# Three light query pieces placed ahead of the first heavy tile in a weight stream

**Trace summary.** The page is one execution under the profiler, slowest core; times in us unless marked ns, Lnnn a source line. Parts: engine busy times, 40 slices in busy tenths (PEclk is TensorE's granted clock), DMA queues, the critical chain, the costliest instruction groups (busy, mean ns, idle before and its releaser), DMA issues.

```text
span 784.8 us, 10093 instructions; the slowest of 8 cores (781.3 to 784.8 us)
## 1 busy us (share of the span) xinstructions
PE 551.7 (70%) x4383; PEld 348.8 (44%) x4383; DVE 333.0 (42%) x513; ACT 171.1 (22%) x236; POOL 82.2 (10%) x84
## 2 busy tenths in 40 slices
PE   3599999999899999999996656566642432222333
PEld 2478787876568787877761201002210100000102
DVE  5934573535545664744450100001427534443333
ACT  3532331341425634322332000001111000000001
POOL 1200000000000000000000000000053623223230
PEclk9699999999999999999996855656555555555555
DMA  8999999999999999999999999999999999999995
GB/s 255 340 299 342 345 347 340 327 345 346 340 332 343 342 345 342 323 348 340 343 329 340 345 344 345 331 343 341 343 332 338 343 345 342 331 339 337 345 330 184
DMA packets 36827, 261.15 MB, mean 333 GB/s; under 512 B 4224, under 2 KB 4356, under 8 KB 5552
## 3 DMA queue, kind: packets, MB, share of 16 engines
q1 hardware_dynamic: 26784, 191.77, 71.9%
q0 software_dynamic: 9664, 68.21, 25.4%
q10 hardware_dynamic: 336, 0.54, 0.4%
HBM read 260.24 MB, written 0.26 MB: 332 GB/s over the span
## 4 chain that ended last, share of the span: by engine, by line
DMA 47%; PE 42%; DVE 6%; issue 3%; ACT 1%; POOL 1%; DVEq 0%
PE bank L346 24%; DMA ring_sb<-peer_u,expert_sb 12%; PE bank L387 10%; DMA ring_sb<-peer_v,expert_sb 9%; DMA ring_sb<-w_wo 7%; DMA ring_sb<-w_bn 3%; DMA ring_sb<-w_bs 3%; DMA ring_sb<-w_wqb 3%; DMA ring_sb<-w_b 3%; DMA ring_sb<-w_v 3%; DMA ring_sb<-w_x 2%; PE bank L363 1%; DMA tok_sb<-x 1%; PE bank L742 1%; PE bank L426 1%
## 5 line engine op out<-in xcount | busy, mean ns | idle before, releaser
L1089 DVE TENSOR_TENSOR ring_lo_sb<-ring_sb,w_hi_sb 128x2048 fp32r<-128x2048 f32 x44 | 100.8, 2290 | 158.1 <-ACT w_hi_sb L822 157.8
L742 PE MATMUL bank<-ring_sb,pick_sb 128*32 128x256 f32 x496 | 58.2, 617 | 129.4 <-DMA ring_sb<-peer_v,expert_sb 98.3
L822 ACT ACTIVATE w_hi_sb<-ring_sb 128x2048 fp32r<-128x2048 f32 x44 | 84.0, 1910 | 171.5 <-DMA ring_sb<-w_x 78.0
L1482 DVE CUSTOM_DVE_ANT_0 ring_sb<-ring_sb,kT_sb 128x2048 f32<-128x2048 f32 x32 | 73.3, 2292 | 112.1 <-DMA ring_sb<-peer_u,expert_sb 112.1
L387 PE MATMUL bank<-ring_sb,late_sb 128*32 128x512 f32 (+1 forms) x512 | 82.1, 772 | 51.7 <-DMA ring_sb<-w_wo 17.7
L742 PEld LDWEIGHTS bank<-ring_sb,pick_sb 128*32 128x32 f32 x496 | 18.8, 155 | 168.6 <-DMA ring_sb<-peer_v,expert_sb 140.2
L346 PEld LDWEIGHTS bank<-h_hi_sb,w_hi_sb 128*128 128x128 f32 x576 | 71.0, 190 | 32.0 <-issue 26.0
L346 PE MATMUL bank<-h_hi_sb,w_hi_sb 128*128 128x256 f32 x576 | 78.3, 289 | 3.9 <-ACT w_hi_sb L822 3.1
L346 PE MATMUL bank<-h_lo_sb,w_hi_sb 128*128 128x256 f32 x576 | 75.0, 283 | 0.0
L346 PE MATMUL bank<-h_hi_sb,ring_lo_sb 128*128 128x256 f32 x576 | 74.9, 283 | 0.0
L346 PEld LDWEIGHTS bank<-h_lo_sb,w_hi_sb 128*128 128x128 f32 x576 | 71.7, 192 | 0.0
(11 more groups left out here) (262 smaller groups left out, 481.9 us busy)
## 6 DMA issues: line engine op xcount, KB each, us to landing
ring_sb<-w_mg SPq DMA_DIRECT2D x32, 1024.0 KB, 16.6
ring_sb<-w_q SPq DMA_DIRECT2D x16, 1024.0 KB, 10.9
ring_sb<-w_z SPq DMA_DIRECT2D x16, 1024.0 KB, 16.2
ring_sb<-w_x SPq DMA_DIRECT2D x16, 1024.0 KB, 15.5
ring_sb<-w_bn SPq DMA_DIRECT2D x16, 1024.0 KB, 21.6
ring_sb<-w_bs SPq DMA_DIRECT2D x16, 1024.0 KB, 25.8
ring_sb<-w_wo SPq DMA_DIRECT2D x16, 1024.0 KB, 25.7
ring_sb<-w_v SPq DMA_DIRECT2D x8, 1024.0 KB, 22.0
```

What stands on the lines that cost most here:

```text
L742: mm = pe.matmul(bank[h][j * OWN:(j + 1) * OWN, 0:S].rearrange("p (q c) -> p q c", q=2), pick[:, (e % 4) * OWN:(e % 4 + 1) * OWN], by_bloc ...
L822: return act.activation(out, x, ACT.Copy)
L1089: v.tensor_tensor(lo_ap(n), slot_ap(n), hi_of(m).bitcast(F32), ALU.subtract).then_inc(lo_ready, 1)
L1482: v.tensor_tensor_reduce(out=slot_ap(n), in0=slot_ap(n), in1=h_rep, scale=1.0, scalar=0.0, op0=ALU.mult, op1=ALU.add, accum_out=dot[:, e:e ...
```

**Starting point.**

| | us |
|---|---|
| median of 3 runs | 793.32 (792.4 to 793.41) |
| profiled execution, its own time | 786.76 |
| span of its slowest core, number 3 | 784.8 |
| spans of all cores | 781.3 to 784.8 |

**Task.**

```python
h = rmsnorm(x, attn_norm[l])
proj = h @ w_in[l]
q, kv, nsa_g, z, xbc, dt, merge_g = split_columns(proj, IN_SIZES)
o_nsa = native_sparse_attention(q, kv, nsa_g, ...)
o_ssm = mamba2_mixer(z, xbc, dt, ...)
g = jax.nn.sigmoid(merge_g.reshape(B, S, 2, D) + gate_bias[l])
merged = g[:, :, 0] * (o_nsa @ w_branch_nsa[l]) + g[:, :, 1] * (o_ssm @ w_branch_ssm[l])
x = x + merged @ w_out[l]
x = x + peer_ffn(rmsnorm(x, ffn_norm[l]), ...)
```

**Modification.** The list of pieces is put in another order; nothing else in the program differs. The first three q pieces stand right behind `small`, and the other 13 q pieces and the first four z pieces are spread between the 12 heavy tiles, where 16 q pieces and four z pieces were. The list begins small, cmpk, q, cmpk, q, q, cmpk, q, q before, and small, q, q, q, cmpk, q, cmpk, q, cmpk after.

```diff
+AT_ONCE = 3
...
-    first = spread_over(of("cmpk", 4) + of("cmpv", 4) + of("slck", 4), of("q") + of("z")[:4]) + of("w1", 4)
+    first = spread_over(of("cmpk", 4) + of("cmpv", 4) + of("slck", 4), of("q")[AT_ONCE:] + of("z")[:4]) + of("w1", 4)
...
-    return [("small", 0)] + first + second + bn[AFTER_X:] + of("bs") + of("wo") + of("wqa", 8) + of("wqb", 8)
+    return [("small", 0)] + of("q")[:AT_ONCE] + first + second + bn[AFTER_X:] + of("bs") + of("wo") + of("wqa", 8) + of("wqb", 8)
```

**Outcome.** New time over old: 1.0051, so slower.

The changed kernel takes 797.11 us (median of 21 runs, 795.66 to 802.08), the kernel before 793.91 us (median of 21 runs, 790.42 to 817.1). The ratio is 1.0051, with a 95% interval of 1.0036 to 1.0065: slower by 3 to 4 us. Medians are given over all runs of a kernel, while ratios leave out the few runs in which a whole die was disturbed. The profiled execution took 796.45 us.

What follows compares the result with a forecast made beforehand. The prediction took weight transfers by the DMA engines to pace the kernel. A closed gap gains 2.2 us, running dry loses about 1.5, net 0.7 us gained: 792.6 us, between 790.8 and 794.6.

Steps and rivals of the forecast that it cites:

- a gap in the transfers that would close: In 40 to 54 us, 289 GB/s against 342 after, 2.2 us lost; closing from the second refill, up to 2.2 us less.
- a first heavy tile that lands later and lets the DMA engines run dry: DMA engines dry from about 39.5 us plus a restart of some 2 us, losing about 1.5 us once.
- The late landing and its path: Tile lands about 29 us, ScalarE's split ends near 31, h moves back about 3.3, small piece ends near 39, not 35.6.
- The three further slots: Ring of nine slots: three further slots released within about 3 us of the small piece, a light piece taking TensorE about 1.
- TensorE being 3.3 us later costs nothing by itself, since it waits for transfers further on: TensorE's late start after the small piece: no cost of its own, because later it waits for transfers.

**Why the prediction was wrong.**

The forecast was 792.6 us (790.8 to 794.6), most likely no change. Measured were 797.11 us against 793.91 us, a ratio of 1.0051 (1.0036 to 1.0065).

The forecast added up two things: a gap in the transfers that would close (2.2 us gained), and a first heavy tile that lands later and lets the DMA engines run dry (1.5 us lost). It had no term for the clock.

The main cause is a pair of cores at a lower granted clock together with the late landing of the first heavy tile. In all 21 runs of the changed kernel cores 6 and 7 were at 0.734 to 0.754, where the usual is near 0.78, and such a pair set the time in each. The tile had moved from second to fifth place in the stream and landed at 28.8 us; ScalarE waited 7.56 us for it ahead of the copies of h, and TensorE freed its first slot of the ring 4.5 us later than before (mean of the cores: 38.2 us in place of 33.6). On three further chips the clocks of all runs of both kernels are known. Their medians in us, over the runs that the ratios count:

| | before, same chip | without a pair | with a pair |
|---|---|---|---|
| changed kernel | 800.16 | 799.9 (2 runs) | 808.9 (6) |
| changed kernel, another chip | 800.59 | 802.28 (1) | 808.2 (4) |
| changed order, split moved behind the copies of h: early start | 800.16 | 799.0 (2) | 803.4 (5) |
| changed order, tile's transfer issued second: early start | 799.41 | 800.8 (3) | 802.5 (7) |
| changed start, but 20 light pieces between the tiles: late start | 800.59 | 800.34 (1) | 802.66 (1) |
| old order, fewer light pieces between the tiles: early start | 800.59 | 799.6 (8) | 805.3 (2) |
| old order, ScalarE's split held back: late start | 799.41 | 803.9 (4) | none |

With a pair the changed kernel is 7.6 to 8.7 us above the kernel before, and 5.5 of the 8.7 us are gone when the split no longer holds up h. Without a pair it is within 2 us of the kernel before, by three runs.

Which edit brings the pair can be counted too. On those chips, runs in which TensorE used the three q pieces ahead of the first heavy tile had a pair in 23 of 32 cases; all others, with the kernel before among them (0 of 40), in 2 of 54. A late start without the three q pieces had none in 4, fewer light pieces without them 2 in 10. By these counts it is the three q pieces at the front of TensorE's own order, and neither the late landing nor the density alone, that brings the pair; why the clock answers to them is not shown.

Point by point:

- The old gap in the transfers was read rightly on the core that the forecast looked at: 289 GB/s in 40 to 54 us, 2.2 us lost. But this core, number 3, had freed its first slot last of all eight. In 30 to 60 us it moved 317 GB/s, the eight cores 329 in the mean, so that only 1.1 us could be gained on a usual core.
- The late landing and its path were forecast rightly on this core, to 0.3 us: landing 28.8 for about 29, slot free at 38.86 for about 39. The other cores had started earlier, and their mean delay was 4.5 us in place of 3.3.
- The term of the sum that was mis-sized is the one for the transfers: "lose about 1.5 us once", for a net gain of 0.7 us. No row gives the times that it was made of (dry from 39.5 us, a restart of 2 us). The three further slots came as forecast, by 42.36 us, but core 3 lost 3.5 us between 30 and 54 us where it had lost 2.2, and the eight cores lost 2.4 us in 30 to 60 us where they had lost 1.1: in place of 0.7 us gained, 1.3 us lost. The cores at the usual clock show it on the further chips, with mean spans of 796.2 and 796.3 us against 794.9 and 795.4 before.
- The step that failed outright is "TensorE being 3.3 us later costs nothing by itself, since it waits for transfers further on". That was read with every core at the usual clock. On cores 6 and 7 of the changed kernel TensorE was busy 60.00 of 60 us in every stretch from 60 to 420 us, freed slots late, and core 7 had transfers at 315 and 321 GB/s in 240 to 360 us where 341 and 339 stood before. Their spans were 792.8 and 793.5 us against 784.5 to 788.1 on the other six. With a pair, the late start costs about 5 us, as the table shows.
- The other half of the new order, 17 light pieces between 12 heavy tiles in place of 20, costs nothing in the median on its own: with this alone and an early start the kernel took 800.11 us against 800.81 (ratio 0.9996, interval 0.9972 to 1.0021).
- Of the gain that was hoped for, a little came when the wait was gone: the eight cores then moved 332 and 334 GB/s in 30 to 60 us, against 324 and 326 of the kernel before on the same chips, and the two runs without a pair after the split was moved took 799.0 us against 800.2. Pairs hid it in the medians: the ratio was 1.0021 (1.0000 to 1.0042) when the tile's transfer was issued second, and 1.0042 (1.0011 to 1.0074) when the split was moved.

Open are three things. Why the three q pieces at the front bring a pair was not found. Why a late start costs more with a pair is argued from a few traces: on a low-clocked core that started late TensorE did not wait in 360 to 420 us, while on two that started early it did, busy for 58.32 and 54.44 of 60 us. And on the first chip the clocks of the timed runs of before are not known: without its pair the changed kernel would have taken about 791 us there (an estimate, from 788.8 us of the slowest other core and the usual 1.9 us between span and time), which is below the 793.91 us measured before. Either that kernel had such a pair in its usual runs too, and the 0.5% are what the late start costs under it, or something else held it up; no run shows which.

**What to carry to other kernels.**

When a piece moves back in a shared transfer queue, look for the engine that touches it first, and at what stands behind that use in the engine's order: here a copy that nobody needed yet held the copies that everybody waited for. Moving it behind them won back 5.4 of 7.8 us. Before calling a delayed engine harmless because it waits later, ask whether that slack is there on every core and at the lower clock too; the time is that of the slowest core. Read a gap on all cores, as the slowest core may be the one where it is largest. And where runs fall into groups, look at the clock of each core in each run before comparing medians.

**What the runs showed of the hardware.**

- A granted clock between the two levels of 1.2 and 2.4 GHz (0.50 and 1.00 in the rows), on two neighbouring cores together. Core 0 of the kernel with fewer light pieces between the tiles held 0.81 from 54 to 180 us while cores 2 and 3 of its die held 1.00. The clock had been 1.00 while TensorE ran its first heavy tile and fell while it was busy without a break. The Trainium skill, TensorE: Matmul & The Clock Gate, Part 1, tells of a peak-current limiter that sets the clock to 13/16 (0.81) once three cores of a die run dense matmuls. The level agrees with this trace; that the whole die goes there does not, since two cores of four stayed at 1.00, and the measurement decides.
- The pair at the low clock was 6 and 7 in all 21 runs on one chip. On the others it changed from run to run: each of the four pairs of neighbours was seen, and up to three of them in one run (2 to 7, at 0.739 to 0.749).
- DMA engines that are busy need not be at rate: core 3 of the changed kernel moved 276 GB/s in 44 to 48 us at a DMA share of 0.99, where 342 is usual, and core 0 of the kernel before 288 in 54 to 60 us at the same share. Single windows of 4 us scatter, though: core 6 of the changed kernel shows 401 and 293 GB/s in 40 to 44 and 44 to 48 us, at shares of 1.03 and 0.98. The windows of core 3 after the change:

```profile
36.00:40.00 4.00, 3.77 (x56) 2.23 (x57) 4.00 (x4) 2.65 (x4) 1.33 (x1) 0.50 0.75 297
40.00:44.00 4.00, 4.00 (x34) 2.58 (x27) 2.63 (x2) 2.54 (x3) 0.00 (x0) 0.94 0.77 205
44.00:48.00 4.00, 4.00 (x36) 4.00 (x34) 0.87 (x1) 0.00 (x0) 0.00 (x0) 1.00 0.99 276
```

The same window shows the other small cost of the wait: TensorE had idled, its clock stood at 0.50 (1.2 GHz) in 36 to 40 us against 1.00 before, and the small piece and the first q pieces ran at that pace.
